# Hybrid Hyena and mLSTM layer on eight cores: strip barrier, order of the loads behind it, keys and values in groups

## The chip, the cores and the metric

The kernel runs on all eight cores of one Trainium2 chip, with one launch. A core has TensorE (PE; its weight loads are PEld), VectorE (DVE), ScalarE (ACT), GpSimd (POOL) and SyncE (SP), which here issues every load and store. The metric is the device time of the slowest core in microseconds (us). Cores 0 to 3 are one die, cores 4 to 7 the other.

## What is computed

One layer over 1,024 sample tokens and 128 prompt tokens: a normalised input is projected and split into a Hyena long convolution and a bidirectional chunkwise mLSTM; both are joined, projected out and added, and a gated ConvFFN follows. The part that matters here is the mLSTM:

```python
qk = jax.nn.silu(_dwconv1d(u[..., :2 * D_ML], p['ml_conv_w'], p['ml_conv_b']).astype(F32))
q = qk[..., :D_ML].reshape(B, L, ML_HEADS, ML_HD)
k = qk[..., D_ML:].reshape(B, L, ML_HEADS, ML_HD) * (ML_HD ** -0.5)
v = u[..., 2 * D_ML:3 * D_ML].astype(F32).reshape(B, L, ML_HEADS, ML_HD)
...
s = jnp.einsum('bhtd,bhsd->bhts', qc, kc) * jnp.exp(dmat - m_t[..., None])
num = jnp.einsum('bhts,bhse->bhte', s, vc) + w_inter[..., None] * jnp.einsum('bhed,bhtd->bhte', C, qc)
```

with 4 heads of 128 and chunks of 128 tokens, and the Hyena output `irfft(rfft(v) * rfft(k))`.

## The kernel before

All matrix work is in float32. In the first part, `project_and_hyena`, every core computes keys, values and the spectrum of the Hyena product for all 1,152 tokens and stores them in its own scratch memory. Then a barrier of all engines closes that phase, and the second part, `strip_tail`, computes the layer's output for the core's own strip of 180 positions (with margins).

Five instruction lists, one for each engine, are written out by hand, and semaphores order them. Each engine runs its list in order, so whatever a list waits for holds all that stands behind it. SyncE's list is at once the queue of the transfers.

At the end of the first part the last key block (`items[-1]`) is unfinished. ScalarE evacuates its product with the centre tap of the convolution (line 1227), SyncE issues the store of the last quarter of the spectrum (line 796), GpSimd scales four of the strip's eight input chunks (line 441), and every engine enters the barrier.

Behind the barrier:

- TensorE turns the gates (lines 2496 and 2497), transforms Hyena blocks 0 and 1 back (line 456, in `transform_back`), selects the gate rows between them (line 2532), and multiplies the eight strip blocks, four of queries and four of Hyena gates (line 2504). Block 0 waits for the shifted inputs chunk by chunk (`full`), block 1 for the last key's convolution (`key_conved`). Then come transforms 2 and 3, which need the second half of the spectrum (`spectrum_in`), the transposes of the prompt's keys (line 2546), which wait for the keys (`k_in`) and for the taps of all eight blocks (`conved`), and the scores of nine chunks (line 2575) with the numerators (line 2558) a chunk behind.
- ScalarE shifts the eight input chunks (line 2677), copies the gate rows, and applies silu to the last key (line 2685).
- VectorE adds the last key's other two taps (line 2759), copies the gate columns (line 2763), selects the rows for the store (line 2780, `sel_made`), masks the inputs' edges, and applies the taps of strip blocks 0 to 3 (line 2799). Then it waits for the second row load (`rows_in[1]`, line 2360), makes the decays and carried weights, and only then applies the taps of blocks 4 to 7, and weighs the queries. GpSimd does the same decays and weights for direction 0, behind `rows_in[0]`, and its first wait on the values is at line 2473.
- SyncE loads weights, stores the selected rows to scratch (line 2422) and the last key (lines 2425 and 2426), loads the rows back as a broadcast to all partitions (line 2430), loads the second half of the spectrum (line 433, waits for transform 1), the initial states (line 2437), all keys (line 2440) and all values (line 2441), and then further weights.

Of the kernel before, what the change touches and what calls it, by code (L numbers as in the profile page):

```python
# [21 lines left out]
P = 128  # L22
D = 1024
KD = D // P
# [369 lines left out]
STRIP_PAD = 1024  # L394

# [66 lines left out]
def project_and_hyena(nc, io, mem, dram, x, rstd, h_hi, h_lo, stage, first_memory, last_kernel, spec_out, last_out, last_spectrum, strip_loads):  # L462
# [31 lines left out]
    with Phase(nc, "proj") as ph:  # L494
# [128 lines left out]
        def stage_of(n):  # L623
            return stage[:, place_of(n) % ST, :]
# [115 lines left out]
        def last_key(n):  # L740

            b = items[n][1] - NQ
            return dict(out=stage_of(n), src=around(n), head=items[n][1] % CH,
                        taps=[par[:, PA["ml_conv_w"] + 8 * t + b:PA["ml_conv_w"] + 8 * t + b + 1] for t in range(3)])
# [167 lines left out]
        def _(pool):  # L912
# [29 lines left out]
            for n in range(len(items)):  # L942
                u = items[n][2]
                if n == 9:
                    split_constants_lo(0)
                constants_between(n, 0)
                if n == len(items) - 1:
                    pool.wait_ge(x_inverted, 1)
                    scale_inputs(nc, mem, range(0, KD // 2))
                elif kind(n) == "k":  # L950
                    pool.wait_ge(silued, count(n, "k"))
                    nc.gpsimd.tensor_scalar(stage_of(n), stage_of(n), HD ** -0.5, 0.0, ALU.mult, ALU.add).then_inc(scaled, 1)
                if constants_first(n):
# [161 lines left out]
        def _(act):  # L1115
# [71 lines left out]
            for n in range(len(items)):  # L1187
# [35 lines left out]
                else:  # L1223
# [3 lines left out]
                    nc.scalar.activation(target(n), product_at(n), ACT.Identity, scale=w[1], bias=bias).then_inc(center_done, 1)  # L1227
# [929 lines left out]
def strip_tail(nc, io, mem, dram, last_out, last_spectrum, strip_loads):  # L2157
# [15 lines left out]
    with Phase(nc, "strip") as ph:  # L2173
# [43 lines left out]
        key_tapped, key_conved, key_silued, key_scaled = (ph.sem(n) for n in ("key_tapped", "key_conv_done", "key_silu_done", "key_scaled"))  # L2217
        raw_in = [ph.sem(f"weights_loaded{i}") for i in range(SLOTS)]
        down_part = ph.sem("down_part_done")
        k_in, spectrum_in, state_in = ph.sem("keys_in"), ph.sem("spectrum_in"), ph.sem("state_in")  # L2220
        v_in = ph.sem("values_in")
# [196 lines left out]
        def _(sp):  # L2418
# [7 lines left out]
            sp.dma_start(dram["k"][last_key["head"]][:, LS:T], last_key["out"][:, PROMPT]).then_inc(last_out, 16)  # L2426
            sp.wait_ge(rows_out, 32)
# [4 lines left out]
            sp.wait_ge(last_spectrum, 16)  # L2432
            sp.wait_ge(back, 2)
            load_strip_spectrum(sp, mem, dram, 1, spectrum_in)

# [4 lines left out]
            sp.dma_start(kc[:], dram["k"].rearrange("h p t -> p h t")).then_inc(k_in, 16)  # L2440
            sp.dma_start(v[:].rearrange("p c h d -> p c (h d)"), dram["v"].rearrange("c p f -> p c f")).then_inc(v_in, 16)
# [15 lines left out]
        def _(pool):  # L2457
# [3 lines left out]
            scale_inputs(nc, mem, range(KD // 2, KD), scaled)  # L2461
# [8 lines left out]
            pool.wait_ge(v_in, 16)  # L2470
# [21 lines left out]
        def _(pe):  # L2492
# [50 lines left out]
            pe.wait_ge(k_in, 16)  # L2543
# [8 lines left out]
            def numerators(c):  # L2552

                pe.wait_ge(prob_done, c + 1)
                for d in range(2):
# [14 lines left out]
            for c in range(NT):  # L2570
                if c >= 2:
                    pe.wait_ge(prob_done, c - 1)
                on = slice(0, SS) if c < NC else slice(SS, NS)
# [3 lines left out]
                if c == 1:  # L2577
                    keep_busy(3, 3)
                    pe.wait_ge(v_in, 16)
# [88 lines left out]
        def _(act):  # L2668
# [11 lines left out]
            shift(sq, mem["gain_mix"], 0, IN_PARTS, None, shifted, range(0, 1))  # L2680
            act.wait_ge(gates_turned, 1)
            A(rows_turned[:], ps[:, 1, 0:3 * P].rearrange("p (i t) -> p i t", t=P), ACT.Copy).then_inc(rows_copied, 1)
            shift(sq, mem["gain_mix"], 0, IN_PARTS, None, shifted, range(1, KD // 2))
            act.wait_ge(key_conved, 1)
            A(last_key["out"], last_key["out"], ACT.Silu).then_inc(key_silued, 1)
            act.wait_ge(scaled, KD // 2)
            shift(sq, mem["gain_mix"], 0, IN_PARTS, None, shifted, range(KD // 2, KD))
# [66 lines left out]
        def _(dve):  # L2754
            step = Chain(dve, dve_step)
            for t, sem in ((0, key_tapped), (2, key_conved)):
                if t:
                    dve.wait_ge(key_tapped, 1)
                stt(out=last_key["out"], in0=last_key["src"][:, t:t + WT], scalar=last_key["taps"][t], in1=last_key["out"],
                    op0=ALU.mult, op1=ALU.add).then_inc(sem, 1)  # L2760
            dve.wait_ge(gates_turned, 1)
            dve.wait_ge(tables_in, 16)
            nc.vector.tensor_copy(col[:], ps[:, 0, 0:3 * P].rearrange("p (i t) -> p i t", t=P)).then_inc(cols_copied, 1)
# [251 lines left out]
```

## Time and profile before

| | us |
|---|---|
| median of two runs | 707.03 (704.81 and 709.25) |
| the profiled execution | 711.61 |
| its span, core 4, the slowest | 709.6 |
| spans of the other cores | 692.4 to 704.1 |
| TensorE busy in that span | 664.9 (94%) |
| VectorE, ScalarE, GpSimd busy | 392.0, 206.1, 157.3 |

The table is of the slowest core of one execution. A busy TensorE is not one at its peak: the profile gives the granted clock beside it, 1.00 for 2.4 GHz and 0.50 for 1.2 GHz. Times in the rows below are from the span's start of the core that is named, and the cores reach the barrier at different times. The waits name what released an engine, and the chain is followed back from the last instruction.

### The profile page before, as it was taken

The page shows a single profiled execution, that of the slowest core. Times are in us where ns is not written, and L with a number is a line of the kernel's source. Part 1 is how long each engine was busy: PE and PEld are TensorE (multiplying, and loading weights), DVE is VectorE, ACT ScalarE, POOL GpSimd, SP SyncE. Part 2 cuts the span into 40 slices and gives each one's busy share as a digit, 9 for nine tenths or more (in the row PEclk, how much of TensorE's full clock was granted, in tenths as well). Part 3 has the DMA queues.
Part 4 walks back from the last instruction along what each step waited for, and adds up shares of the span by engine and source line. Part 5 has one row for each costly group of instructions (what it writes and reads, how often), then busy time and mean ns, then how long its engine had stood idle before and what let it go on. Part 6 is the DMA issues. An engine that isn't in the chain of part 4 may idle for free. (4 is left out here: it accounts for less than half of the span.)

```text
span 709.6 us, 10106 instructions; the slowest of 8 cores (692.4 to 709.6 us)
## 1 busy us (share of the span) xinstructions
PE 664.9 (94%) x4071; PEld 597.2 (84%) x4071; DVE 392.0 (55%) x881; ACT 206.1 (29%) x335; POOL 157.3 (22%) x140
## 2 busy tenths in 40 slices
PE   4599897899999999999999998999999999999995
PEld 1144896776779989999999898999979999999995
DVE  3377637921112633587989518468557777777112
ACT  3355596411213122243223622101232121212001
POOL 2332296712020221410001316360000101010000
PEclk9998889899999999998989986899998888888998
DMA  5999051558850115354448989933265555555730
GB/s 136 317 346 320 15 208 60 188 216 308 303 182 1 60 53 185 99 190 143 61 156 280 254 256 332 282 137 109 65 212 178 178 178 178 179 179 179 228 128 34
DMA packets 74278, 126.25 MB, mean 178 GB/s; under 512 B 5133, under 2 KB 62197, under 8 KB 68599
## 3 DMA queue, kind: packets, MB, share of 16 engines
q1 hardware_dynamic: 73795, 125.56, 55.0%
q8 instruction: 32, 0.52, 0.3%
q14 instruction: 15, 0.12, 0.1%
q10 hardware_dynamic: 436, 0.04, 0.1%
HBM read 110.30 MB, written 15.29 MB: 177 GB/s over the span
## 5 line engine op out<-in xcount | busy, mean ns | idle before, releaser
L2504 PE MATMUL psum<-strip_squares,strip_weights 128*128 128x180 f32 (+1 forms) x896 | 165.5, 355 | 0.8 <-DVE strip_squares L2888 0.8
L2504 PEld LDWEIGHTS psum<-strip_squares,strip_weights 128*128 128x128 f32 x896 | 163.3, 215 | 2.6 <-issue 1.6
L2905 DVE SCALAR_TENSOR_TENSOR strip_conv_acc<-psum,par,strip_conv_acc 128x120 f32<-128x120 f32 (+1 forms) x352 | 92.3, 339 | 37.8 <-ACT strip_conv_acc L2734 37.8
L260 PE MATMUL psum<-head_big_hi,w_hi 128*128 128x256 f32 (+3 forms) x386 | 105.9, 342 | 2.9 <-POOL head_big_lo L679 2.9
L264 PE MATMUL psum<-head_big_hi,w_lo 128*128 128x256 f32 (+3 forms) x386 | 102.6, 334 | 0.0
L262 PE MATMUL psum<-head_big_lo,w_hi 128*128 128x256 f32 (+3 forms) x386 | 102.5, 333 | 0.0
L260 PEld LDWEIGHTS psum<-head_big_hi,w_hi 128*128 128x128 f32 x386 | 70.0, 199 | 15.9 <-issue 12.4
L262 PEld LDWEIGHTS psum<-head_big_lo,w_hi 128*128 128x128 f32 x386 | 69.8, 199 | 4.2
L264 PEld LDWEIGHTS psum<-head_big_hi,w_lo 128*128 128x128 f32 x386 | 69.7, 199 | 4.3
L915 POOL TENSOR_TENSOR w_lo<-w_raw,w_hi 128x2048 fp32r<-128x2048 f32 (+1 forms) x6 | 28.0, 4668 | 105.9 <-ACT w_hi L1121 105.9
L2734 ACT ACTIVATE strip_conv_acc<-psum,par 128x144 f32<-128x144 f32 x44 | 20.7, 471 | 102.0 <-PE psum L2504 102.0
L2489 POOL TENSOR_TENSOR strip_gated<-strip_conv_acc 128x144 f32<-128x144 f32 x22 | 10.3, 492 | 171.8 <-DVE strip_conv_acc L2905 171.8
L2504 PE MATMUL psum<-strip_gated,strip_weights 128*128 128x144 f32 x352 | 46.6, 299 | 0.0
L2504 PEld LDWEIGHTS psum<-strip_gated,strip_weights 128*128 128x128 f32 x352 | 46.6, 202 | 0.0
L260 PE MATMUL psum<-w_hi,head_big_hi 128*128 128x272 f32 (+1 forms) x144 | 41.6, 289 | 0.0
L262 PE MATMUL psum<-w_lo,head_big_hi 128*128 128x272 f32 (+1 forms) x144 | 41.3, 287 | 0.0
L264 PE MATMUL psum<-w_hi,head_big_lo 128*128 128x272 f32 (+1 forms) x144 | 41.3, 287 | 0.0
L1227 ACT ACTIVATE head_stage<-psum,par 128x1154 f32<-128x1154 f32 x8 | 10.5, 1316 | 60.5 <-PE psum L264 60.5
L260 PEld LDWEIGHTS psum<-w_hi,head_big_hi 128*128 128x128 f32 x144 | 27.6, 192 | 0.0
L264 PEld LDWEIGHTS psum<-w_hi,head_big_lo 128*128 128x128 f32 x144 | 27.6, 192 | 0.0
L262 PEld LDWEIGHTS psum<-w_lo,head_big_hi 128*128 128x128 f32 x144 | 27.5, 191 | 0.0
L1477 DVE SCALAR_TENSOR_TENSOR hyx_x<-psum,par,hyx_x 128x1154 f32<-128x1154 f32 x4 | 5.7, 1421 | 38.0 <-ACT hyx_x L1227 38.0
(338 smaller groups left out, 1038.2 us busy)
## 6 DMA issues: line engine op xcount, KB each, us to landing
strip_weights<-ffn_w_up SPq DMA_DIRECT2D x22, 1024.0 KB, 6.5
later_ada<-ada_w SPq DMA_DIRECT2D x16, 1024.0 KB, 8.7
filt_ada<-ada_w SPq DMA_DIRECT2D x8, 1024.0 KB, 13.8
w_raw<-w_in SPq DMA_DIRECT2D x8, 1024.0 KB, 6.7
strip_weights<-ffn_w_down SPq DMA_DIRECT2D x8, 1024.0 KB, 5.7
strip_weights<-w_in SPq DMA_DIRECT2D x6, 1024.0 KB, 14.9
rownorm_x<-x_sample SPq DMA_DIRECT2D x8, 512.0 KB, 8.7
scratch_kt<-kt_spec SPq DMA_DIRECT2D x4, 1024.0 KB, 4.1
```

The costliest lines, as they stand in the source:

```text
L260: ins = nc.tensor.matmul(out, wh, x_hi(k, i), start=begin, stop=False)
L262: ins = nc.tensor.matmul(out, wh, x_lo(k, i), start=False, stop=False)
L264: ins = nc.tensor.matmul(out, wl, x_hi(k, i), start=False, stop=end)
L915: nc.gpsimd.tensor_tensor(weight_part("lo", u), raw(u), weight_part("hi", u).bitcast(F32), ALU.subtract)\
L1227: nc.scalar.activation(target(n), product_at(n), ACT.Identity, scale=w[1], bias=bias).then_inc(center_done, 1)
L1477: stt(out=out, in0=src[:, 0:WT], scalar=w[0], in1=out, op0=ALU.mult, op1=ALU.add).then_inc(tap_done, 1)
L2489: gtt(g[:, n, :], acc[:, (4 * i + 2 + j) % 8, :], acc[:, (4 * i + j) % 8, :], ALU.mult).then_inc(gated, 1)
L2504: ins = nc.tensor.matmul(out, weight_block(u, k, j), x_of(k), start=first and k == 0, stop=last and k == n - 1)
L2734: A(own_grid(acc[:, n % 8, :]), strip_grid(up_bank(n))[:, :, 1:1 + OWN_W], ACT.Identity, scale=tap_weight(i, loc, 4), bias=ffn_bias(i, loc ...
L2905: ins = stt(out=out, in0=strip_grid(up_bank(n))[:, r0 + dy:r1 + dy, 1 + dx:1 + dx + OWN_W], scalar=tap_weight(i, loc, t), in1=out, op0=ALU ...
```

## The change

Four things are changed, all around the barrier and behind it.

1. The centre tap of the last key moves from ahead of the barrier to behind it, as ScalarE's first work there. VectorE copies the gate columns first and waits for it (`key_centered`). GpSimd scales two input chunks ahead of the barrier instead of four, and ScalarE's shifts take the others one after another; the silu of the last key comes behind shift 5 instead of shift 3.
2. SyncE loads the second half of the spectrum ahead of the two row loads.
3. Keys and values are loaded in four groups of two chunks each, key group and value group in turn; the first group has the prompt's chunk too. There are ten loads where there were two.
4. TensorE waits for each group on its own, and GpSimd for the first value group.

The core of the diff:

```diff
+SCALED_BEFORE = 2
+CHUNK_GROUPS = ((0, 1), (2, 3), (4, 5), (6, 7))
+def group_of(c):
+    return 0 if c == NT - 1 else c // 2
+def pieces_of(i):
+    return [CHUNK_GROUPS[i]] + ([(NT - 1, NT - 1)] if i == 0 else [])
...
-                    scale_inputs(nc, mem, range(0, KD // 2))
+                    scale_inputs(nc, mem, range(0, SCALED_BEFORE))
...
-                    nc.scalar.activation(target(n), product_at(n), ACT.Identity, scale=w[1], bias=bias).then_inc(center_done, 1)
+                    if n < len(items) - 1:
+                        nc.scalar.activation(target(n), product_at(n), ACT.Identity, scale=w[1], bias=bias).then_inc(center_done, 1)
...
+            sp.wait_ge(last_spectrum, 16)
+            sp.wait_ge(back, 2)
+            load_strip_spectrum(sp, mem, dram, 1, spectrum_in)
             sp.wait_ge(rows_out, 32)
             for d in range(2):
...
-            sp.wait_ge(last_spectrum, 16)
-            sp.wait_ge(back, 2)
-            load_strip_spectrum(sp, mem, dram, 1, spectrum_in)
...
-            sp.dma_start(kc[:], dram["k"].rearrange("h p t -> p h t")).then_inc(k_in, 16)
-            sp.dma_start(v[:].rearrange("p c h d -> p c (h d)"), dram["v"].rearrange("c p f -> p c f")).then_inc(v_in, 16)
+            for i in range(len(CHUNK_GROUPS)):
+                for first, last in pieces_of(i):
+                    on = slice(P * first, P * last + P)
+                    sp.dma_start(kc[:, :, on], dram["k"].rearrange("h p t -> p h t")[:, :, on]).then_inc(k_in[i], 16)
+                for first, last in pieces_of(i):
+                    sp.dma_start(v[:, first:last + 1].rearrange("p c h d -> p c (h d)"), dram["v"][first:last + 1].rearrange("c p f -> p c f"))\
+                      .then_inc(v_in[i], 16)
...
-            pe.wait_ge(k_in, 16)
+            pe.wait_ge(k_in[0], 32)
...
+                if 0 < c < NC and group_of(c) != group_of(c - 1):
+                    pe.wait_ge(k_in[group_of(c)], 16)
...
-            shift(sq, mem["gain_mix"], 0, IN_PARTS, None, shifted, range(0, 1))
+            A(last_key["out"], last_key["src"][:, 1:1 + WT], ACT.Identity, scale=last_key["taps"][1], bias=last_key["bias"]).then_inc(key_centered, 1)
             act.wait_ge(gates_turned, 1)
...
+            dve.wait_ge(gates_turned, 1)
+            nc.vector.tensor_copy(col[:], ps[:, 0, 0:3 * P].rearrange("p (i t) -> p i t", t=P)).then_inc(cols_copied, 1)
+            dve.wait_ge(key_centered, 1)
             for t, sem in ((0, key_tapped), (2, key_conved)):
```

SyncE's list behind the barrier, from the store of the selected rows to the values, before; a row is a line of the code, what is written and read, and its shape:

```order
L2422 DMA scratch_scan_rows<-strip_selected 36x60 x2
L2257 DMA strip_weights<-w_in 128x8x256
L2425 DMA scratch_k<-head_stage 128x1024
L2426 DMA scratch_k<-head_stage 128x128
L2430 DMA strip_rows<-scratch_scan_rows 128x2160 x2
L433 DMA strip_spectrum<-scratch_ys 128x2x2048
L2437 DMA front_gates<-start_by_key 128x1032
L2440 DMA strip_keys<-scratch_k 128x4x1152
L2441 DMA strip_values<-scratch_v 128x9x512
```

The same place in the changed kernel, up to the first group:

```order
L2434 DMA scratch_scan_rows<-strip_selected 36x60 x2
L2269 DMA strip_weights<-w_in 128x8x256
L2437 DMA scratch_k<-head_stage 128x1024
L2438 DMA scratch_k<-head_stage 128x128
L444 DMA strip_spectrum<-scratch_ys 128x2x2048
L2445 DMA strip_rows<-scratch_scan_rows 128x2160 x2
L2448 DMA front_gates<-start_by_key 128x1032
L2454 DMA strip_keys<-scratch_k 128x4x256
L2454 DMA strip_keys<-scratch_k 128x4x128
L2456 DMA strip_values<-scratch_v 128x2x512
L2456 DMA strip_values<-scratch_v 128x512
```

The spectrum (`strip_spectrum`) now stands ahead of the rows, and instead of the two whole loads there are the first group's keys, two chunks and the prompt's, and its values; the other groups follow in the same way.

ScalarE's list at the barrier (the two branches) before, where `head_stage` is the last key and `strip_squares` an input chunk:

```order
L1184 ACTIVATE hyf_gate_small<-hyf_gate_small 128x1
L1227 ACTIVATE head_stage<-psum,par 128x1154
L284 UNCONDITIONAL_BRANCH
L2667 UNCONDITIONAL_BRANCH
L2677 ACTIVATE strip_squares<-strip_squares,mod,gain_mix 128x192
```

The same place in the changed kernel:

```order
L1195 ACTIVATE hyf_gate_small<-hyf_gate_small 128x1
L284 UNCONDITIONAL_BRANCH
L2687 UNCONDITIONAL_BRANCH
L2700 ACTIVATE head_stage<-psum,par 128x1154
L2702 ACTIVATE strip_gate_rows_turned<-psum 128x384
L2697 ACTIVATE strip_squares<-strip_squares,mod,gain_mix 128x192
```

The centre tap of the key has moved behind the branches, ahead of the copy of the gate rows and of the first shift.

## Rows read from the trace of the kernel before

**Rows 1.** Chain that ended last, core 4, 425 to 452: start us, us, what.

```profile
433.58 5.28 PE psum L456 x32
...
447.30 0.93 PE psum L2546 x4
448.22 2.99 PE psum L2575 x16
```

**Rows 2.** TensorE's waits, core 4, 370 to 560: released by, total us, times, longest.

```profile
PE psum L456 <- DMA strip_spectrum<-scratch_ys: 2.2, 1, 2.2
PE psum L2496 <- PEq L284: 1.7, 1, 1.7
PE psum L2504 <- DVE strip_squares L2888: 0.8, 1, 0.8
```

**Rows 3.** Timeline, core 4, barrier: start us, us, engine, line, what, [idle before].

```profile
392.27 1.78 SPq L796 DMA_DIRECT2D scratch_ys<-hyf_v_spectrum  x1
...
393.75 1.31 ACT L1227 ACTIVATE head_stage<-psum,par 128x1154 f32<-128x1154 f32 x1 [2.00 <-PE psum L264]
...
395.37 0.74 PE L2496 MATMUL psum<-ident,front_gates 128*128 128x128 f32 x5 [1.66 <-PEq L284]
```

**Rows 4.** Timeline, core 1, barrier and the first transform behind it.

```profile
387.36 3.50 SPq L796 DMA_DIRECT2D scratch_ys<-hyf_v_spectrum  x1
...
391.43 0.74 PE L2496 MATMUL psum<-ident,front_gates 128*128 128x128 f32 x5 [3.57 <-PEq L284]
...
392.22 6.78 PE L456 MATMUL psum<-strip_consts,strip_spectrum 128*128 128x80 f32 x32
```

**Rows 5.** Timeline, core 4, SyncE's issue of the key's store and the rows.

```profile
402.85 4.51 SPq L2425 DMA_DIRECT2D scratch_k<-head_stage  x1
...
410.87 1.08 SPq L2430 DMA_DIRECT2D strip_rows<-scratch_scan_rows  x2
```

**Rows 6.** Timeline, core 4: strip blocks, first uses of the loads, taps, scores.

```profile
404.80 26.58 PE L2504 MATMUL psum<-strip_squares,strip_weights 128*128 128x216 f32 x128
...
422.57 1.86 POOL L2360 TENSOR_TENSOR strip_decay<-strip_rows,strip_consts 128x640 f32<-128x640 f32 x2 [19.75 <-DMA strip_rows<-scratch_scan_rows]
...
427.94 1.24 DVE L2360 TENSOR_TENSOR strip_decay<-strip_rows,strip_consts 128x640 f32<-128x640 f32 x2 [9.33 <-DMA strip_rows<-scratch_scan_rows]
...
435.17 1.57 POOL L2389 TENSOR_TENSOR strip_rows<-strip_rows,strip_queries 128x640 f32<-128x640 f32 x1 [0.72 <-DMA front_gates<-start_by_key]
...
440.15 3.10 DVE L2799 SCALAR_TENSOR_TENSOR strip_x<-psum,par,strip_x 128x180 f32<-128x180 f32 x8
...
448.02 3.19 PE L2575 MATMUL psum<-strip_queries,strip_keys 128*128 128x160 f32 x16
...
449.82 0.19 POOL L2473 COPY p_prompt_weighted_values<-strip_gate_columns 128x4 f32<-128x4 f32 x1 [11.61 <-DMA strip_values<-scratch_v]
```

**Rows 7.** Timeline, core 1: the spectrum's issue, transform 2, the key transposes.

```profile
408.79 0.37 SPq L433 DMA_DIRECT2D strip_spectrum<-scratch_ys  x1
...
436.79 3.69 PE L456 MATMUL psum<-strip_consts,strip_spectrum 128*128 128x80 f32 x32
...
444.75 0.63 PE L2546 MATMUL psum<-ident,strip_keys 128*128 128x128 f32 x4
```

**Rows 8.** Instructions on the spectrum's tile, core 1: us from issue to landing.

```profile
DMA to landing us min/median/max: 19.0/19.0/19.0
```

**Rows 9.** Timeline, core 0: transform 2 and the scores.

```profile
425.85 7.11 PE L456 MATMUL psum<-strip_consts,strip_spectrum 128*128 128x80 f32 x32 [2.91 <-DMA strip_spectrum<-scratch_ys]
...
442.12 4.26 PE L2575 MATMUL psum<-strip_queries,strip_keys 128*128 128x160 f32 x16
```

**Rows 10.** Windows, core 4: PE, PEld, DVE, ACT, POOL busy; granted clock, DMA share, GB/s.

```profile
408.00:410.00 2.00, 2.00 (x13) 2.00 (x12) 0.81 (x2) 0.50 (x1) 0.00 (x0) 1.00 0.89 212
436.00:438.00 2.00, 2.00 (x12) 2.00 (x11) 1.97 (x2) 0.00 (x0) 1.92 (x2) 0.52 1.00 363
450.00:452.00 2.00, 2.00 (x12) 1.52 (x12) 1.74 (x8) 0.16 (x1) 2.00 (x4) 1.00 0.96 254
```

More of the change, by code:

```diff
@@ L742, in last_key @@
             b = items[n][1] - NQ
-            return dict(out=stage_of(n), src=around(n), head=items[n][1] % CH,
+            return dict(out=stage_of(n), src=around(n), head=items[n][1] % CH, bias=par[:, PA["ml_conv_b"] + b:PA["ml_conv_b"] + b + 1],
                         taps=[par[:, PA["ml_conv_w"] + 8 * t + b:PA["ml_conv_w"] + 8 * t + b + 1] for t in range(3)])
@@ L2216, in strip_tail @@
         causal = cut["causal"].rearrange("p (k d t) -> p k d t", k=2, d=2)
-        key_tapped, key_conved, key_silued, key_scaled = (ph.sem(n) for n in ("key_tapped", "key_conv_done", "key_silu_done", "key_scaled"))
+        key_centered, key_tapped, key_conved, key_silued, key_scaled = (ph.sem(n) for n in ("key_centered", "key_tapped", "key_conv_done", "key_silu_done", "key_scaled"))
         raw_in = [ph.sem(f"weights_loaded{i}") for i in range(SLOTS)]
         down_part = ph.sem("down_part_done")
-        k_in, spectrum_in, state_in = ph.sem("keys_in"), ph.sem("spectrum_in"), ph.sem("state_in")
-        v_in = ph.sem("values_in")
+        spectrum_in, state_in = ph.sem("spectrum_in"), ph.sem("state_in")
+        k_in, v_in = ([ph.sem(f"{what}_in{i}") for i in range(len(CHUNK_GROUPS))] for what in ("keys", "values"))
         rows_out, rows_in = ph.sem("rows_out"), [ph.sem(f"rows_in{d}") for d in range(2)]
@@ L2459, in _ @@
             step = Chain(pool, pool_step)
-            scale_inputs(nc, mem, range(KD // 2, KD), scaled)
+            scale_inputs(nc, mem, range(SCALED_BEFORE, KD), scaled)
             pool.wait_ge(key_silued, 1)
@@ L2468, in _ @@
             weigh_queries(nc.gpsimd, 0, step)
-            pool.wait_ge(v_in, 16)
+            pool.wait_ge(v_in[0], 32)
             for d in range(2):
@@ L2554, in numerators @@
                 pe.wait_ge(prob_done, c + 1)
+                if 0 < c < NC and group_of(c) != group_of(c - 1):
+                    pe.wait_ge(v_in[group_of(c)], 16)
                 for d in range(2):
@@ L2572, in _ @@
                     pe.wait_ge(prob_done, c - 1)
+                if 0 < c < NC and group_of(c) != group_of(c - 1):
+                    pe.wait_ge(k_in[group_of(c)], 16)
                 on = slice(0, SS) if c < NC else slice(SS, NS)
@@ L2578, in _ @@
                     keep_busy(3, 3)
-                    pe.wait_ge(v_in, 16)
+                    pe.wait_ge(v_in[0], 32)
                     pe.wait_ge(hy_kept, CH)
@@ L2678, in shift @@
                     ins.then_inc(done, 1)
-            shift(sq, mem["gain_mix"], 0, IN_PARTS, None, shifted, range(0, 1))
+            A(last_key["out"], last_key["src"][:, 1:1 + WT], ACT.Identity, scale=last_key["taps"][1], bias=last_key["bias"]).then_inc(key_centered, 1)
             act.wait_ge(gates_turned, 1)
             A(rows_turned[:], ps[:, 1, 0:3 * P].rearrange("p (i t) -> p i t", t=P), ACT.Copy).then_inc(rows_copied, 1)
-            shift(sq, mem["gain_mix"], 0, IN_PARTS, None, shifted, range(1, KD // 2))
+            shift(sq, mem["gain_mix"], 0, IN_PARTS, None, shifted, range(SCALED_BEFORE))
+            for k in range(SCALED_BEFORE, 6):
+                act.wait_ge(scaled, k + 1 - SCALED_BEFORE)
+                shift(sq, mem["gain_mix"], 0, IN_PARTS, None, shifted, range(k, k + 1))
             act.wait_ge(key_conved, 1)
             A(last_key["out"], last_key["out"], ACT.Silu).then_inc(key_silued, 1)
-            act.wait_ge(scaled, KD // 2)
-            shift(sq, mem["gain_mix"], 0, IN_PARTS, None, shifted, range(KD // 2, KD))
+            act.wait_ge(scaled, KD - SCALED_BEFORE)
+            shift(sq, mem["gain_mix"], 0, IN_PARTS, None, shifted, range(6, KD))
             def strip_center(b):
@@ L2760, in _ @@
                     op0=ALU.mult, op1=ALU.add).then_inc(sem, 1)
-            dve.wait_ge(gates_turned, 1)
             dve.wait_ge(tables_in, 16)
-            nc.vector.tensor_copy(col[:], ps[:, 0, 0:3 * P].rearrange("p (i t) -> p i t", t=P)).then_inc(cols_copied, 1)
             def keep_back(c):
```

## The prediction

> **What bounds the kernel now.** I read the chain of work that ended last first. On the slowest core, core 4, it runs through the stretch that the diff touches: TensorE's inverse transforms of blocks 2 and 3 start at 433.58 us, its key transposes at 447.30, its scores at 448.22, and from there on it is TensorE's own work [rows 1]. So the question is how far the start of the scores, which I call S, moves. What lies behind S is not touched except for the waits on keys and values.
>
> Second, TensorE's waits. In the whole stretch only the barrier (1.7 us) and the second spectrum load (2.2 us) stopped it for more than a microsecond. No wait on keys or values is among them [rows 2]. So grouped loads of these have no wait of TensorE to take away.
>
> Third, the timeline of three cores, because the cores come through in two ways. Core 4 leaves the barrier, does transforms 0 and 1 and the eight strip blocks by 431.38 (404.80 + 26.58), and waits for the spectrum [rows 6]; the transforms after that wait run at a granted clock of 0.52, which is the 1.2 GHz level [rows 10]: 13.7 us from 433.58 to 447.30 [rows 1]. Core 1 stood 3.57 us at the barrier and ran transform 0 at the slow level (6.78 us) [rows 4]; it had no wait later and its transforms 2 and 3 took 8.0 us, from 436.79 to 444.75 [rows 7]. Core 0 is of core 4's kind [rows 9]. Each of these three pays the slow clock once, either ahead of the blocks or behind them.
>
> **The change part by part.**
>
> *Barrier.* ScalarE's centre tap of the last key (1.31 us) and two of GpSimd's scalings go behind the barrier. On core 4 the centre tap ends at 395.06 and SyncE's spectrum store, whose issue takes 1.78 us, ends at 394.05; TensorE restarts at 395.37 [rows 3]. On core 1 SyncE's issue of that store takes 3.50 us and ends at 390.86, and TensorE restarts 0.57 us later [rows 4]: there the store holds the barrier, and the diff leaves the store alone. So the new barrier opens 0.57 us after SyncE: at 394.62 on core 4, a gain of 0.75 us, and a gain of nothing on core 1.
>
> *Work moved behind it.* The tap makes ScalarE's list 1.31 us longer, VectorE copies the gate columns before the key's other taps, and the key's store to memory comes some 2 us later on SyncE. TensorE first does 9.4 us of transposes and transforms (395.37 to 404.80 on core 4) [rows 3, 6], then takes the shifted inputs one chunk after another, and asks for the key's convolution only at block 1. I cost this at nothing; if that cover were gone it would cost the tap's 1.31 us. What stands behind the store on SyncE is the spectrum and the rows. The store's issue was held for 4.51 us to 407.36 on core 4 [rows 5], so issuing it 2 us later, still ahead of 407, moves nothing there.
>
> *Spectrum ahead of rows.* This is the term that matters. Before, SyncE issued the two broadcast row loads at 410.87 and the spectrum right behind them [rows 5]. First uses follow the landings: rows 0 at 422.57 (GpSimd), rows 1 at 427.94 (VectorE), the spectrum 5.6 us later at 433.58 (TensorE), the states at 435.17, the values at 449.82 [rows 1, 6]. That is the order of issue, and the transfer engines are at a share of 0.89 just before [rows 10]. The same bytes in another order end at the same time: the spectrum lands 5.6 us after rows 0 used to begin, rows 0 began about 5.4 us (the step from rows 0 to rows 1) before 422.57, so the spectrum lands at about 422.8, rows 0 at 428.2, and rows 1 at 433.5, where the spectrum was.
>
> TensorE gains by that: blocks done at 430.6 (431.38 less 0.75), spectrum there, no wait, transforms at the fast level in core 1's 8.0 us, done at 438.6 instead of 447.3.
>
> VectorE loses. It stood 9.33 us for rows 1, then made the decays and carried weights, and only then the taps of strip blocks 4 to 7, which end at 443.25 (440.15 + 3.10), 15.31 us after rows 1 [rows 6]. TensorE's key transposes wait for the last of these taps, in the code before and after. With rows 1 at 433.5 they end at 448.85, 10 us after TensorE is done. The transposes take 0.93 us at the slow level [rows 1], so S is 449.8 instead of 448.22: **1.6 us later on core 4**.
>
> On core 0 the spectrum landed at 425.85; with rows 1 there, taps at 441.16 and transposes behind them, S is 442.1, and it was 442.12 [rows 9]: no change. On core 1 the spectrum landed at 427.8 (issued 408.79, 19.0 us to land) [rows 7, 8]; the taps would end at 443.1, before TensorE's own 444.75: no change, as long as the rows come at most 1.6 us later than that.
>
> The unknown is when rows 1 land. From below: 3 us later than now, if the two loads partly overlap (S on core 4 1.0 us earlier: 427.94 + 3 + 15.31 + 0.93 = 447.2). From above: 2 us behind the old spectrum time, because the rows now also wait for transform 1, which the spectrum waited for (S 3.6 us later). I take the conserved order, 433.5, because every landing in the rows keeps the order of issue.
>
> *Clock at S.* On core 4 TensorE would stand some 10 us before S. Its scores took 3.19 us, core 0's, which began and stayed at the slow level, 4.26 [rows 6, 9]; a core that is still slow at S pays up to 1.1 us more, S plus 2.7 in all. The Trainium skill, "TensorE: Matmul & The Clock Gate", Part 1, says that the throttled clock is the default and that activity releases it; by that rule the scores start slow on every core that stood, and core 4's sum is 2.7 us rather than 1.6. The rows bear the fall out (0.52 after a 2.2 us wait) and also the quick return: core 4 is at 1.00 again at 450 to 452, 2 to 4 us into its scores [rows 10]. I keep 1.6 and hold 2.7 for the range.
>
> *Groups.* The keys and values filled 14.65 us between the states' landing (435.17) and the values' (449.82) [rows 6]. Group 0 (two chunks and the prompt) is a third of either, so keys of group 0 come near 437.6 and values near 440.1, ahead of 448.85; the last group still lands near 450, and the score loop asks for it six chunks after S. Eight more issues on SyncE at some 0.4 us each [rows 7] push weights that TensorE needs only after the loop. No gain, no cost.
>
> **Sum.** The profiled execution took 711.61 us (span 709.6). With S 1.6 us later on its slowest core it would be 713.2. The median of the two runs is 707.03, 4.6 lower; the same 1.6 us gives 708.6. I round to 708.5.
>
> **Rivals.**
>
> A, faster: the rows don't move. If the rings have a hole between the key's store and 411, the spectrum fits into it, rows 1 stay at 427.94, S is 444.2 (427.94 + 15.31 + 0.93) on core 4, 4.0 us earlier: 703.0. For it: the transfer share is 0.89 and not 1 [rows 10]. Against it: the spectrum needs 5.6 us and a share of 0.89 leaves a few tenths; on core 1's kind the gain is nothing, since TensorE is last there. It decides for A if rows 1 land less than 2 us later than now.
>
> B, slower: the new 10 us stand of TensorE leaves it at the slow level well into the score loop. Core 0 was slow from 425.85 through the end of its scores at 446.4, 20 us [rows 9]. If S is followed by 20 us of that, work worth 10 us takes 20; less the part counted, about 8 us more: 716.6. Against it: core 4's return by 452 [rows 10]. It decides for B if the granted clock is 0.5 later than 5 us behind S.
>
> C: the change does not do what it says, because neither TensorE's keys nor values were late [rows 2]. For the groups this is my forecast already; by itself it gives 707.0.
>
> **How the numbers follow.** The forecast, VectorE's chain taking the spectrum's place with S moved by 0 to 3 us, has 0.63 (C is its lower end); A 0.20; B 0.12; 0.05 is left for the start of the strip going otherwise. The forecast's own range is 706 to 712. For 8 in 10 I reach into A and B, and the two runs of before lie 4.4 us apart: 701 to 715. Two per cent, about what a measurement of this kernel can tell from no change, is 14.1 us; none of the cases reaches it alone. Faster 0.02, within 0.95, slower 0.03.
>
> **What would show each step.** In the profile after: TensorE without a wait on the spectrum and with transforms 2 and 3 near 8 us on cores 0, 4 and 7; rows 1's wait on VectorE some 5 us longer; TensorE's key transposes released by VectorE's taps; no wait on any key or value group. I am wrong if rows 1 land as early as now (A), or the clock stays low behind S (B), or if the barrier loses more than 1 us on cores whose store holds it.

## Result: 0.63% slower, and the profile after

| | before | changed |
|---|---|---|
| median, us (runs) | 706.75 (38) | 710.99 (39) |
| ratio, 95% interval | | 1.0063 [1.0042, 1.0084] |
| profiled execution, us | 711.61 | 711.87 |
| slowest core and its span | 4, 709.6 | 4, 710.0 |

The change costs 4.2 us, 3.0 to 5.9 by the interval: less than the 2% that I set for "same", more than the measurement leaves in doubt, and more than the 1.5 us that I forecast (708.5 against the 707.03 of before that I had then). The two profiled executions differ by 0.3 us only; one execution of before lay 4.9 us above its median, that of the changed kernel 0.9. So the stages are compared by their length behind the barrier, not by the two spans. In some executions some cores stand at a mean granted clock near 0.93 or below, the others near 0.97, and take longer whatever the kernel; nearly all executions of e9 to e12 below have such cores, so for these I compare the mean span of the cores above 0.955, and the ratio formed for e12, 1.0344 [1.0245, 1.0443], says nothing of the kernels, as it sets two runs with such cores (704.20 and 706.08) against two of before without (680.49 and 682.93).

TensorE's waits on core 4, 370 to 570 us (released by: total us, times, longest), beside [rows 2]:

```profile
PE psum L2562 <- DVE strip_x L2823: 11.3, 1, 11.3
PE psum L2512 <- PEq L284: 2.0, 1, 2.0
PE psum L2651 <- ACT strip_h_part L2740: 1.0, 1, 1.0
PE psum L2520 <- DVE strip_squares L2912: 0.8, 1, 0.8
```

The spectrum's wait of 2.2 us is gone. In its place the key transposes (L2562) stand 11.3 us for VectorE's taps (L2823). The barrier (L2512) still costs 2.0.

The chain that ended last on core 4 (start us, us, what), beside [rows 1], now leaves TensorE:

```profile
407.17 0.32 SPq L2445
407.53 22.65 DMA strip_rows<-scratch_scan_rows
430.21 1.04 DVE strip_decay L2372 x2
...
442.72 1.63 DVE strip_rows L2394
...
447.07 0.41 DVE strip_x L2823
447.62 1.09 PE psum L2562 x4
448.71 4.16 PE psum L2595 x16
```

It comes from SyncE's issue of the rows through their transfer and VectorE's decays, weights and taps. Before, this stretch of the chain was TensorE's transforms.

The timeline of core 4 (start us, us, engine, line, what, [idle before]), beside [rows 3, 5, 6]:

```profile
389.35 2.83 SPq L807 DMA_DIRECT2D scratch_ys<-hyf_v_spectrum  x1
...
392.75 0.74 PE L2512 MATMUL psum<-ident,front_gates 128*128 128x128 f32 x5 [2.04 <-PEq L284]
...
405.77 0.61 SPq L444 DMA_DIRECT2D strip_spectrum<-scratch_ys  x1
...
407.17 1.07 SPq L2445 DMA_DIRECT2D strip_rows<-scratch_scan_rows  x2
...
425.47 1.86 POOL L2372 TENSOR_TENSOR strip_decay<-strip_rows,strip_consts 128x640 f32<-128x640 f32 x2 [22.92 <-DMA strip_rows<-scratch_scan_rows]
...
428.17 3.69 PE L467 MATMUL psum<-strip_consts,strip_spectrum 128*128 128x80 f32 x32
...
430.21 1.03 DVE L2372 TENSOR_TENSOR strip_decay<-strip_rows,strip_consts 128x640 f32<-128x640 f32 x2 [13.20 <-DMA strip_rows<-scratch_scan_rows]
...
434.43 8.26 DVE L2394 TENSOR_TENSOR strip_prob<-strip_prob,strip_gate_columns 128x80 f32<-128x80 f32 x6
...
441.13 1.04 POOL L2490 TENSOR_TENSOR p_prompt_weighted_values<-strip_values,strip_gate_columns 128x512 f32<-128x512 f32 x1
...
444.38 3.10 DVE L2823 SCALAR_TENSOR_TENSOR strip_x<-psum,par,strip_x 128x180 f32<-128x180 f32 x8
...
448.50 4.37 PE L2595 MATMUL psum<-strip_queries,strip_keys 128*128 128x160 f32 x16
```

TensorE's transforms take 3.69 and 3.78 us, at the fast level, and are done at 435.9. VectorE's rows land 37.5 us behind TensorE's restart at the barrier (430.21 less 392.75); it was 32.6 (427.94 less 395.37) [rows 3, 6]. VectorE's chain from there to the last tap takes 17.27 us (444.38 + 3.10 less 430.21); it was 15.31. The scores take 4.37 us; they took 3.19 [rows 6].

The windows of core 4 (PE, PEld, DVE, ACT, POOL busy; granted clock, DMA share, GB/s), beside [rows 10]:

```profile
437.00:447.00 10.00, 0.00 (x0) 0.00 (x0) 9.72 (x12) 0.00 (x0) 6.42 (x7) 0.60 1.05 308
448.00:450.00 2.00, 2.00 (x10) 2.00 (x9) 1.97 (x8) 1.23 (x2) 0.00 (x0) 0.50 1.05 307
450.00:452.00 2.00, 2.00 (x10) 2.00 (x9) 1.22 (x7) 0.65 (x1) 0.00 (x0) 0.50 0.99 259
452.00:454.00 2.00, 2.00 (x8) 1.28 (x8) 1.54 (x8) 0.00 (x0) 1.38 (x1) 0.84 0.94 249
```

TensorE does nothing from 437 to 447 and starts the scores at 1.2 GHz; it is at the fast level again between 452 and 454.

All cores, worked out from their timelines; all times in us, S (the start of the scores) and the end (the third product behind the score loop, L2600, now L2620) counted from TensorE's restart at the barrier:

| core | S before | S after | wait for taps after | scores before | scores after | end before | end after |
|---|---|---|---|---|---|---|---|
| 0 | 52.6 | 54.9 | 12.6 | 4.26 | 3.45 | 86.0 | 87.4 |
| 1 | 53.8 | 53.3 | 1.6 | 2.34 | 3.40 | 85.3 | 85.8 |
| 2 | 55.3 | 52.0 | 10.2 | 2.34 | 4.47 | 86.8 | 85.6 |
| 3 | 53.7 | 57.5 | 5.9 | 2.34 | 4.47 | 85.2 | 91.1 |
| 4 | 52.7 | 55.8 | 11.3 | 3.19 | 4.37 | 85.0 | 89.2 |
| 5 | 54.7 | 54.3 | 9.9 | 2.34 | 4.47 | 86.2 | 87.9 |
| 6 | 52.5 | 54.7 | 2.1 | 2.34 | 4.47 | 84.0 | 88.6 |
| 7 | 51.1 | 54.2 | 11.5 | 3.77 | 3.48 | 84.0 | 86.8 |
| mean | 53.3 | 54.6 | | | | 85.3 | 87.8 |

Before, no core's key transposes waited for a tap; now all eight do. The stage is 2.5 us longer in the mean, half of it ahead of S and half behind, and 4.2 us on core 4, the slowest. Cores 0, 4 and 7 ran the first transforms at the fast level before, and after the change also cores 2 and 5, whose rows so set one kind of core against the other; without these two the end is 3.2 us later in the mean.

Core 3 shows why the cores that run the first transforms at the slow level lose too (timeline):

```profile
400.54 7.09 PE L467 MATMUL psum<-strip_consts,strip_spectrum 128*128 128x80 f32 x32
...
408.47 0.37 SPq L444 DMA_DIRECT2D strip_spectrum<-scratch_ys  x1
...
408.88 0.94 SPq L2445 DMA_DIRECT2D strip_rows<-scratch_scan_rows  x2
...
430.34 1.51 DVE L2372 TENSOR_TENSOR strip_decay<-strip_rows,strip_consts 128x640 f32<-128x640 f32 x2 [7.15 <-DMA strip_rows<-scratch_scan_rows]
...
447.26 1.09 PE L2562 MATMUL psum<-ident,strip_keys 128*128 128x128 f32 x4 [5.86 <-DVE strip_x L2823]
```

The spectrum may be loaded only behind transform 1, whose last products (L469) end at 408.39 here, and the rows stand behind the spectrum: they are issued 18.3 us behind the restart (390.61). Before, the same core issued them 12.7 us behind it.

### The profile page after: what moved, and what is told of

The parts are those of the page before. It is cut to its first block and busy times, and to the rows that moved or that the text cites. A ratio compares the mean times of both kernels' runs of the same rounds, so it can differ in the third digit from the quotient of the medians.

```text
span 710.0 us, 10121 instructions; the slowest of 8 cores (691.2 to 710.0 us)
## 1 busy us (share of the span) xinstructions
PE 659.1 (93%) x4071; PEld 592.2 (83%) x4071; DVE 393.8 (55%) x881; ACT 205.6 (29%) x335; POOL 157.5 (22%) x140
## 5 line engine op out<-in xcount | busy, mean ns | idle before, releaser
L262 PE MATMUL psum<-w_lo,head_big_hi 128*128 128x272 f32 (+1 forms) x144 | 41.3, 287 | 0.0
L264 PE MATMUL psum<-w_hi,head_big_lo 128*128 128x272 f32 (+1 forms) x144 | 41.3, 287 | 0.0
```

The lines of the kernel that those rows point to most:

```text
L262: ins = nc.tensor.matmul(out, wh, x_lo(k, i), start=False, stop=False)
L264: ins = nc.tensor.matmul(out, wl, x_hi(k, i), start=False, stop=end)
```

## The experiments

The theory: rows behind the spectrum land later, VectorE's chain is the last to end, and the rest of the change does nothing. The rivals: the groups or the barrier cost something, or the clock alone does. For the first eight runs the kernel before took 679.6 us (e1 to e4) and 680.0 us (e5 to e8), so I compare ratios.

**The parts alone.** e1 takes the order of the loads back out of the changed kernel:

```diff
-            sp.wait_ge(last_spectrum, 16)
-            sp.wait_ge(back, 2)
-            load_strip_spectrum(sp, mem, dram, 1, spectrum_in)
             sp.wait_ge(rows_out, 32)
             for d in range(2):
...
+            sp.wait_ge(last_spectrum, 16)
+            sp.wait_ge(back, 2)
+            load_strip_spectrum(sp, mem, dram, 1, spectrum_in)
```

> The changed kernel with the two row loads ahead of the spectrum again; barrier, groups and group waits stay. Theory (the order costs: the rows come 5 us later and VectorE's taps of blocks 4 to 7 with them): the time falls by 3 to 4.5 us, to 706.5 to 708, VectorE gets the second rows about 31 us behind the barrier instead of 36 to 38, and TensorE waits for the spectrum again on cores that enter fast. Rival 1 (the groups cost: small transfers, GpSimd's early weighting beside VectorE's chain): within 1 us of the changed kernel's 711. Rival 2 (the barrier part costs): within 1 us of 711.

Measured 679.77 us, ratio 1.0003 [0.9988, 1.0018]. TensorE's longest wait in this stretch on the slowest core, 6, is the old one again:

```profile
PE psum L467 <- DMA strip_spectrum<-scratch_ys: 4.6, 1, 4.6
```

e2 is the reverse: the kernel before with these lines moved up and nothing else.

```diff
+            sp.wait_ge(last_spectrum, 16)
+            sp.wait_ge(back, 2)
+            load_strip_spectrum(sp, mem, dram, 1, spectrum_in)
             sp.wait_ge(rows_out, 32)
             for d in range(2):
...
-            sp.wait_ge(last_spectrum, 16)
-            sp.wait_ge(back, 2)
-            load_strip_spectrum(sp, mem, dram, 1, spectrum_in)
```

> The kernel before with only the spectrum's load put ahead of the two row loads. Theory (the order costs): 3 to 4 us slower than before, 710 to 711, with TensorE's key transposes released by VectorE's taps on every core. Rival 1 (the groups cost): within 1 us of before. Rival 2 (the barrier part costs): within 1 us of before.

Measured 684.40 us, ratio 1.0067 [1.0044, 1.0089]: the whole loss, with the new wait on all eight cores, here on the slowest, 7:

```profile
PE psum L2545 <- DVE strip_x L2798: 4.3, 1, 4.3
```

e3 puts only the groups into the kernel before, with their waits:

```diff
+            for i in range(len(CHUNK_GROUPS)):
+                for first, last in pieces_of(i):
...
-            pe.wait_ge(k_in, 16)
+            pe.wait_ge(k_in[0], 32)
```

> The kernel before with only the keys and values in four groups, each waited for on its own. Theory (the order costs): within 1 us of before, since TensorE waited for neither. Rival 1 (the groups cost): 2 to 4 us slower than before, GpSimd's weighting of the prompt's values some 10 us earlier and VectorE's chain from the second rows to the last tap 17 us instead of 15.4.

Measured 679.42 us, ratio 1.0000 [0.9988, 1.0011]. e4 keeps only the barrier's part of the change: e1's order, and whole loads.

```diff
-            for i in range(len(CHUNK_GROUPS)):
-                for first, last in pieces_of(i):
...
+            sp.dma_start(kc[:], dram["k"].rearrange("h p t -> p h t")).then_inc(k_in, 16)
+            sp.dma_start(v[:].rearrange("p c h d -> p c (h d)"), dram["v"].rearrange("c p f -> p c f")).then_inc(v_in, 16)
```

> The kernel before with only the barrier part: the key's centre tap and two scalings behind the barrier, the gate columns copied first. Theory: 0 to 1 us faster than before, since SyncE's spectrum store holds the barrier on most cores; the store of the key comes 2 us later and delays nothing. Rival 2 (the barrier part costs): 2 to 4 us slower than before, the rows landing later behind the later key store.

Measured 680.26 us, ratio 1.0008 [0.9994, 1.0022]. e5 is the changed kernel with whole loads, the same two lines in its own order.

> The changed kernel with keys and values as one load each again (barrier part and spectrum first stay). Theory (the order costs, and the groups cost nothing on TensorE's path): 0.4 to 0.7% slower than before, as the changed kernel is (0.63%). A smaller theory beside it: the early value group lets GpSimd weigh the prompt's values beside VectorE's chain, which made that chain 17.2 us instead of 15.4; with whole loads it is 15.4 again and the scores start 1.5 us earlier. Rival (the groups hide a wait that the order made): 1% slower than before or more, with TensorE waiting for keys or values.

Measured 684.75 us, ratio 1.0062 [1.0042, 1.0081]. So the order alone carries the loss; groups and barrier are worth nothing that can be measured, alone or together. The one profile of each run says the same. In the four kernels with the rows first (before, e1, e3, e4) the score loop ends 82.7 to 85.3 us behind the restart in the mean over the cores; in the four with the spectrum first (changed, e2, e5, and e6 below) it ends at 86.2 to 87.8. The spread also shows how far the mean of a single profile can be trusted.

**VectorE's chain.** It took 17.27 us where I had 15.31. GpSimd now weighs the prompt's values (L2490, from 441.13) beside it; before, it did so at 449.82 [rows 6], behind the last tap. e6 moves that weighing behind the weighed queries:

```diff
+            pool.wait_ge(qn_done[0], 1)
+            pool.wait_ge(qn_done[1], 1)
             pool.wait_ge(v_in[0], 32)
             for d in range(2):
...
-            pool.wait_ge(qn_done[0], 1)
-            pool.wait_ge(qn_done[1], 1)
```

> The changed kernel with GpSimd's weighting of the prompt's values put behind its wait for both directions' queries, so that it no longer runs beside VectorE's chain. Theory (the two engines hold each other up when both read on-chip memory): the chain from the second rows to the last tap falls from 17.2 to about 15.5 us, the scores start 1.5 us earlier, 0.3 to 0.5% slower than before instead of 0.63%. Rival (the chain is longer for another reason, transfers landing or the rows' time): chain and time unchanged.

Measured 685.60 us, ratio 1.0054 [1.0034, 1.0074]. The chain is 15.3 to 15.6 us on all eight cores, as in e5. In the changed kernel it is 16.3 to 17.3 us on seven cores, and 14.4 on core 1, where the weighing starts only behind the six products of L2394. On core 2 (timeline) these six, 7.64 us in the changed kernel, take 5.91; over the cores they vary from 5.89 to 7.40 here and from 5.72 to 8.26 there, so the chain is the safer measure.

```profile
434.81 5.91 DVE L2394 TENSOR_TENSOR strip_prob<-strip_prob,strip_gate_columns 128x80 f32<-128x80 f32 x6
...
446.49 1.05 POOL L2492 TENSOR_TENSOR p_prompt_weighted_values<-strip_values,strip_gate_columns 128x512 f32<-128x512 f32 x1
```

The cause of the longer chain is shown; what it costs in time can't be told from nothing, since the two intervals overlap.

e7 takes the taps out from behind the rows instead:

```diff
-            for b in range(CH):
+            for b in range(2 * CH):
                 strip_conv(b)
             decay_arguments(nc.vector, 1)
             carried_weights(nc.vector, 1, step)
-            for b in range(CH, 2 * CH):
-                strip_conv(b)
```

> The changed kernel with VectorE's taps of strip blocks 4 to 7 put ahead of its decays and carried weights, that is ahead of its wait for the second rows. Theory (TensorE waits for these taps alone): its key transposes follow transforms 2 and 3 with no wait, 44 to 52 us behind the barrier, and the wait moves to the state products, which need VectorE's weighed queries, about 54 us behind it; the score loop ends 5 to 8 us earlier than in the changed kernel, 0 to 0.6% faster than before. Rival (TensorE's slow clock after any stand is what costs): the transposes come early, but the loop ends within 2 us of the changed kernel, 0.4 to 0.7% slower than before.

Measured 681.39 us, ratio 1.0023 [1.0005, 1.0042]: two thirds of the loss come back, not all of it and no gain on top, so my expectation of this run missed. On core 0 (timeline) the taps end with the last block, and the key transposes wait for nothing (on core 5 alone they wait 1.3 us, for the keys):

```profile
431.51 0.84 DVE L2823 SCALAR_TENSOR_TENSOR strip_x<-psum,par,strip_x 128x180 f32<-128x180 f32 x2 [2.08 <-ACT strip_x L2715]
432.27 3.16 DVE L2372 TENSOR_TENSOR strip_decay<-strip_rows,strip_consts 128x640 f32<-128x640 f32 x2
...
438.73 0.64 PE L2562 MATMUL psum<-ident,strip_keys 128*128 128x128 f32 x4
...
445.77 2.41 PE L2605 MATMUL psum<-strip_rows,front_gates 128*128 128x160 f32 x16 [1.66 <-issue]
```

But now VectorE turns to the rows only behind the last block, 45.1 us behind the restart on this core (432.27 less 387.12). TensorE now stands ahead of the state products (L2605), which need VectorE's weighed queries and the Hyena blocks that it takes up behind them: 1.7 us here, 1.6 to 8.1 over the cores. The loop ends at 85.4 to 86.6 on the cores that run the first transforms at the slow level. On the others it ends at 78.7 to 84.1. The delay has moved from the taps to what VectorE does behind the rows.

**The clock.** e8 fills TensorE's wait with 24 spare products of 512 columns, whose result isn't used (e11 later has 5):

```diff
             pe.wait_ge(k_in[0], 32)
+            pe.wait_ge(hy_kept, 2)
+            keep_busy(6, 24)
             pe.wait_ge(conved, 2 * CH)
```

> The changed kernel with 24 spare matrix products of 512 columns (some 10 us) in TensorE's wait for the last tap; their results are not used. Theory (VectorE sets the start of the scores, the clock adds the rest): the scores start at the same time and run at the fast level, 2.3 us instead of 3.5 to 4.5, so 1 to 2 us faster than the changed kernel, 0.3 to 0.5% slower than before. Rival (the slow clock behind the stand is the larger part): 3 us faster or more, level with before.

Measured 699.66 us, ratio 1.0281 [1.0259, 1.0303]. I had sized the products wrongly: 24 (48 matmuls in the profile) take 20.85 us on core 1 (timeline), twice what I meant, and TensorE is then late itself.

```profile
424.97 20.85 PE L2526 MATMUL psum<-par,ident 128*128 128x512 f32 x48
...
446.09 2.34 PE L2597 MATMUL psum<-strip_queries,strip_keys 128*128 128x160 f32 x16
```

All that it tells is that the scores take 2.34 us on all eight cores when TensorE hasn't stood, and S to the end of the loop 31.4 to 31.6 us; in the changed kernel that is 32.5 to 33.9.

**A version that should beat both.** From here on mean spans are compared. Each has a standard error of 0.4 to 0.7 us, the cores taken as independent. e9 issues the rows that VectorE waits for first, then the spectrum, then GpSimd's rows:

```diff
+            load_rows(1)
             sp.wait_ge(last_spectrum, 16)
             sp.wait_ge(back, 2)
             load_strip_spectrum(sp, mem, dram, 1, spectrum_in)
-            sp.wait_ge(rows_out, 32)
-            for d in range(2):
...
+            load_rows(0)
```

> The changed kernel with the row load for VectorE first, then the spectrum, then the row load for GpSimd. Theory (VectorE's rows are what counts; the spectrum must be there by the end of the blocks; GpSimd's chain has room): VectorE gets its rows about 26 us behind the barrier, no core's TensorE waits for the spectrum or for the last tap, the scores start 44 to 46 us behind the barrier on cores that enter fast and about 52 on cores that enter slow; 5 to 8 us faster than the changed kernel, level with before to 0.5% faster, because the slowest cores are then those that enter slow. Rival (any wait behind the spectrum costs as much): GpSimd's later rows hold the state products, the score loop ends within 2 us of the changed kernel, 0.4 to 0.7% slower than before.

Measured 706.42 us beside 705.75; mean span 673.0 us (38 cores) beside 673.7 (62), less than the error of the difference (0.8). The profile is clear all the same: no core waits for a tap. One part of the expectation missed: TensorE still stands for the spectrum on cores 0, 4 and 7 (1.8, 1.2 and 0.5 us), and behind it core 0 runs transforms 2 and 3 in 5.84 and 7.09 us. VectorE's chain is 9.8 us on the cores that leave the barrier fast; on core 4 (timeline):

```profile
415.62 2.87 DVE L2394 TENSOR_TENSOR strip_prob<-strip_prob,strip_gate_columns 128x80 f32<-128x80 f32 x6
...
422.72 2.44 POOL L2372 TENSOR_TENSOR strip_decay<-strip_rows,strip_consts 128x640 f32<-128x640 f32 x2 [27.21 <-DMA strip_rows<-scratch_scan_rows]
```

The six products take 2.87 us with GpSimd idle. Five of the eight cores ran their first transform wholly or partly at the slow level (4.74 to 6.96 us).

e10 adds two spare products to e9 at the end of TensorE's list ahead of the barrier:

```diff
+            for _ in range(2):
+                nc.tensor.matmul(ps[:, 6, :], mem["ident"][:], mem["par"][:, 0:512], start=True, stop=True)
```

> The kernel of the split row loads with two spare products of 512 columns (1.7 us, results not used) at the end of TensorE's list ahead of the barrier. Theory (a core that stands at the barrier runs its transforms at the slow level and pays some 8 us for it): fewer cores enter slow, the scores start 44 to 46 us behind the barrier on nearly all, 0.5 to 1.2% faster than before. Rival (the slow entry does not come from the stand at the barrier): the share of cores that enter slow is unchanged and the time is that of the split loads without the products, or up to 1 us above it.

Measured 704.33 us beside 705.75; mean span 672.6 us (38 cores) beside 673.7, little more than the error of the difference (0.9). Seven of eight cores run all transforms at the fast level. e11 is e8 with five products:

> The changed kernel with 5 spare products of 512 columns (4.3 us at the fast level, measured 0.86 us each) in TensorE's wait for the last tap, instead of the 24 that took longer than the wait. Theory (VectorE sets the start of the scores, the slow clock behind the stand adds 1 to 2 us): on cores that enter slow, whose stand is 2 to 5 us, the scores start at the same time, run at 2.34 us instead of 3.5 to 4.5, and 0.3 to 0.5% slower than before in all. Rival (the clock adds nothing to the end of the loop): 0.6% slower than before, as the changed kernel.

Measured 710.58 us beside 705.75; mean span 677.9 us (70 cores) beside 673.7, no better than the changed kernel's loss of 4.2. Six of eight cores' scores are fast (2.34 to 2.80 us), yet on cores 0, 5 and 7, which left the barrier slow, S is 55.5 to 57.5 and the loop ends at 86.9 to 88.9. It doesn't settle what the scores' clock is worth by itself.

e12 is e10's kernel again.

> The kernel of e10_split_and_busy again, timed in five rounds beside the kernel before: the changed kernel with VectorE's rows issued first, then the spectrum, then GpSimd's rows, and two spare products of 512 columns (their result isn't used) at the end of TensorE's list ahead of the barrier. Theory (the rows that VectorE's taps wait for are late only because the spectrum and the other rows go ahead of them, and the transforms run at the slow level where TensorE waits too long for its block): no key transpose waits for a tap on any core, most cores start the scores 41 to 44 us behind the barrier in place of 51 to 57, the score loop ends 79 to 85 us behind it in place of 85 to 91, and the kernel is 0.5 to 1.2% faster than before. Rival (what these cores gain in this stage they give back at the next exchange between the cores, or the slowest core doesn't change): within 0.2% of before.

Measured 704.30 us (6 runs) beside 707.06 (11). The mean span is 671.8 us (26 cores) beside 673.9 (54), 0.3% less. On core 1 TensorE's waits, and then the barrier in the timeline:

```profile
PE psum L2611 <- POOL strip_rows L2405: 3.2, 1, 3.2
PE psum L2518 <- PEq L284: 1.6, 1, 1.6
PE psum L2568 <- DMA strip_keys<-scratch_k: 1.5, 1, 1.5
PE psum L467 <- DMA strip_spectrum<-scratch_ys: 0.5, 1, 0.5
```

```profile
384.54 1.88 PE L1120 MATMUL psum<-par,ident 128*128 128x512 f32 x4
...
388.01 0.74 PE L2518 MATMUL psum<-ident,front_gates 128*128 128x128 f32 x5 [1.59 <-PEq L284]
...
388.81 3.70 PE L467 MATMUL psum<-strip_consts,strip_spectrum 128*128 128x80 f32 x32
```

All eight cores run the first transform in 3.7 us, S is at 41.3 to 44.6, and the loop ends at 79.6 to 83.8 in place of 85.6 to 91.1 after the change. In the mean over the cores it ends at 81.6 us. That is 3.7 earlier than in the profile of before, but only 1.1 and 1.4 earlier than in e3 and e4, whose times were those of the kernel before. GpSimd's weighed queries, whose rows now come last, stop TensorE for 3.2 us in it on this core (3.0 to 5.3 over the eight), and the keys for 1.5. The mean span shows 2.1 us, with an error of 0.9; what the spare products cost, 1.9 us ahead of the barrier, wasn't tried. That this version is faster than before is likely by the spans, and not shown for the slowest core, which is the metric.

## Why the prediction was right, and where it missed

**Right: the mechanism, and its side.** The spectrum's wait went, transforms 2 and 3 ran fast on cores 0, 4 and 7, VectorE's rows came later, and its taps released the key transposes. e1 and e2 show that the order of the loads alone does it.

**Right: the barrier.** SyncE's spectrum store holds it: TensorE restarts 0.57 us behind the end of its issue on core 4 (389.35 + 2.83, then 392.75), as on core 1 before [rows 4]. The gain of 0.75 us that I counted on core 4 didn't come, since that issue took 2.83 us this time and not 1.78; the part alone measured nothing (e4).

**Right: the groups.** Nothing, alone (e3) or with the rest (e5). Two things I hadn't seen: the earlier values let GpSimd weigh them beside VectorE's chain, and the new issues aren't 0.4 us each, as that of the first two value loads takes 13.22 us on core 4. TensorE waits for no key and no value all the same.

**Missed: the sum.** I had 1.6 us, and the medians differ by 4.2. On core 4 the terms were:

| term | predicted | measured |
|---|---|---|
| barrier | -0.75 | none (wait 2.04, was 1.66) |
| rows at VectorE, behind the restart | 38.9 | 37.5 |
| VectorE's chain to the last tap | 15.31 | 17.27 |
| S behind the restart | 55.2 | 55.8 |
| scores and loop at the slow clock | 0 (1.1 held for the range) | 1.1 |

The rows' landing was 1.4 us too late by my sum and the chain 2.0 us too short; that leaves 0.6. With the barrier's 0.75 and the clock's 1.1 the 1.6 us become 4.05. The loop's end by the table above is 4.2 us later (85.0 to 89.2), the rest being the start of the scores before, 448.02 in the timeline and 448.22 in the chain. That this equals the difference of the medians is one core's agreement in one profile of each, not more. I should have taken the clock's term, since the same rows showed me that TensorE would stand for 10 us. The Trainium skill, "TensorE: Matmul & The Clock Gate", Part 1, has the throttled clock as the default that activity releases; by that rule the sum was 2.7 us rather than 1.6. The windows agree with it (0.50 from 448 to 452).

**Missed: "core 1: no change".** I held that the cores with slow first transforms lose nothing as long as the rows come at most 1.6 us later than the spectrum did. Core 1 nearly kept to it: it waits 1.6 us, S is 0.5 us earlier, and its loop ends 0.5 us later. Core 6 loses 2.2 us at S and 4.6 at the end. Core 3 loses most: its rows are issued 18.3 us behind the restart instead of 12.7, its taps are 5.9 us late, S is 3.8 us later and its loop ends 5.9 us later. That rows wait for transform 1 stood in my upper bound (S 3.6 us later), as a size for core 4; it belonged to this kind of core, where transform 1 is the late one.

**The rivals.** A (703.0) fell: VectorE's rows came 4.9 us later behind the restart on core 4, not less than 2. B (716.6) fell: the clock comes back between 3.5 and 5.5 us behind S (0.84 from 452 to 454), which is close to the 5 us that I gave as its point. C is what e3 shows for the groups alone.

## What to carry to other kernels

Ahead of moving a load, add to each landing the work that its consumer still does before the engine at the end of the path may go on: here the spectrum had 8 us of transforms behind it and VectorE's rows 15 to 17 us, so the rows belong first. A load put ahead of another in one queue also hands it its waits, and these cost most on the core where the awaited work is latest. And a wait that moved from ahead of a stage to its end left the next stage at the slow clock here: the scores took 2.34 us on five cores before, and 3.40 to 4.47 on all eight after.

## What the runs showed of the hardware

VectorE's six products of 128x80 elements take 2.87 us with GpSimd idle (e9, core 4), 5.90 and 5.91 where GpSimd makes its last weight and weighs its queries meanwhile (before, core 4; e6, core 2), and 8.26 where it is still at its own six products when they start and weighs the values as they end (changed kernel, core 4). GpSimd's own six take 4.35 us with VectorE idle (e9, core 4), and 5.01 and 5.67 beside VectorE's chain (changed kernel, core 4; e6, core 2). The Trainium skill, "SBUF — State Buffer", Who interferes with whom, has it that a VectorE instruction with two inputs in SBUF and a GpSimd instruction that reads SBUF contend and one of them blocks. The trace agrees in that both get slower, VectorE's products by a factor of two to three and GpSimd's by 1.2 to 1.3. So GpSimd's half of a job beside VectorE's wasn't free, and letting VectorE go first shortened its chain from 15.3 to 9.8 us (core 4, before and e9).

With two spare products of 512 columns (1.88 us) ahead of the barrier, TensorE stood there for 0.3 to 1.7 us on 15 of 16 cores and ran the first transform at 2.4 GHz; on the sixteenth it stood 2.6 us and ran slow (e10, e12). Without them (e9) it stood 1.4 to 1.8 us on the three cores that ran fast, and 3.2 to 5.1 on the five that ran slow, wholly or in part. Whether the work itself helps, or only the shorter stand, isn't shown; in e3 two cores stood 3.2 and 3.4 us and ran fast.

SyncE's issue of the first two value loads took 12.94 us in e12 (411.30 to 424.24 on core 1), where a later one took 0.92: the next keys are issued only at 424.28. This isn't counted as a wait of SyncE; it is seen in the length of the issue alone, and its cause isn't shown.
